# Differential attention stage: the order of VectorE's weight combinations and score minima

**Profiler page.** The page is one execution under the profiler, slowest core; times in us unless marked ns, Lnnn a source line. Parts: engine busy times, 40 slices in busy tenths (PEclk is TensorE's granted clock), DMA queues, the critical chain, the costliest instruction groups (busy, mean ns, idle before and its releaser), DMA issues. The chain is left out here.

```text
span 1887.7 us, 28473 instructions
## 1 busy us (share of the span) xinstructions
PE 1633.7 (87%) x8308; PEld 1207.1 (64%) x8308; DVE 1138.0 (60%) x1947; ACT 732.8 (39%) x1947; POOL 1043.9 (55%) x1927
## 2 busy tenths in 40 slices
PE   6869889899888968888999988998988975489999
PEld 1247657576666736676877766876776754366886
DVE  2469677676776635776756978665786753125521
ACT  2333223232232323556655655665554653210000
POOL 4658667767666536787456887556578633200000
PEclk9889999999999979999999999999998996689999
DMA  8764576656548341321025222223233013154441
GB/s 292 251 190 131 165 232 196 207 164 213 188 144 277 118 132 60 90 84 51 23 79 154 82 75 66 68 84 101 88 92 112 24 59 120 56 156 144 145 134 58
DMA packets 169628, 241.00 MB, mean 128 GB/s; under 512 B 15393, under 2 KB 82090, under 8 KB 169458
## 3 DMA queue, kind: packets, MB, share of 16 engines
q1 hardware_dynamic: 137970, 205.55, 34.5%
q10 hardware_dynamic: 28432, 25.21, 4.2%
q0 software_dynamic: 3072, 8.43, 1.1%
HBM read 211.37 MB, written 27.76 MB: 127 GB/s over the span
## 5 line engine op out<-in xcount | busy, mean ns | idle before, releaser
L589 POOL TENSOR_TENSOR s_ring<-s_ring,s_q_row 128x1024 f32<-128x1024 f32 x128 | 316.0, 2485 | 48.7 <-DMA s_ring<-in_cache_k 45.1
L1064 PE MATMUL s_z<-g_w_hi,s_h_hi 128*128 128x512 f32 x512 | 228.4, 446 | 22.3 <-DVE s_h_lo L963 15.8
L1606 PE MATMUL s_z<-g_w_hi,s_h_hi 128*128 128x512 f32 x512 | 225.1, 440 | 24.8 <-DVE s_h_lo L1501 14.3
L1066 PE MATMUL s_z<-g_w_hi,s_h_lo 128*128 128x512 f32 x512 | 206.8, 404 | 0.0
L1065 PE MATMUL s_z<-g_w_lo,s_h_hi 128*128 128x512 f32 x512 | 205.4, 401 | 0.0
L1608 PE MATMUL s_z<-g_w_hi,s_h_lo 128*128 128x512 f32 x512 | 205.2, 401 | 0.0
L1607 PE MATMUL s_z<-g_w_lo,s_h_hi 128*128 128x512 f32 x512 | 204.5, 399 | 0.0
L1350 ACT ACTIVATE s_p<-s_sc,s_neg_max 128x1024 f32<-128x1024 f32 (+4 forms) x192 | 167.0, 874 | 77.0 <-DVE s_neg_max L1531 49.6
L1655 PE MATMUL s_o<-s_v,s_aT 128*128 128x128 f32 x1088 | 168.7, 298 | 15.5 <-ACT s_aT L1331 15.4
L1655 PEld LDWEIGHTS s_o<-s_v,s_aT 128*128 128x128 f32 x1088 | 147.2, 204 | 52.8 <-ACT s_aT L1331 49.2
L963 DVE TENSOR_TENSOR s_h_lo<-g_hT,s_h_hi 128x512 fp32r<-128x512 f32 x128 | 159.0, 1281 | 6.6 <-ACT s_h_hi L854 4.0
(11 more groups left out here) (241 smaller groups left out, 3561.0 us busy)
## 6 DMA issues: line engine op xcount, KB each, us to landing
s_ring<-in_cache_k SPq DMA_DIRECT2D x256, 256.0 KB, 3.0
s_ring<-in_cache_v SPq DMA_DIRECT2D x256, 256.0 KB, 2.9
w_raw<-in_w_in SPq DMA_DIRECT2D x8, 2048.0 KB, 9.8
x_in<-in_x_prompt SPq DMA_DIRECT2D x16, 512.0 KB, 7.0
s_table<-c_rope_ret ACTq DMA_DIRECT2D x64, 128.0 KB, 3.4
s_w_raw<-in_w_in ACTq DMA_DIRECT2D x32, 256.0 KB, 3.6
u_scratch<-s_gate POOLq DMA_DIRECT2D x32, 256.0 KB, 2.6
s_u_in<-u_scratch SPq DMA_DIRECT2D x16, 512.0 KB, 4.8
```

The costliest lines, as they stand in the source:

```text
L589: pool.tensor_tensor(slot[:], slot[:], bc(R.q_row[:].unsqueeze(1), [P, 2, 512]), ALU.mult).then_inc(R.keys_times_q, 1)
L1064: pe.matmul(b[:], hi[:, c, :], g.w_hi[:, wc, :], start=(wc == 0), stop=False)
L1066: last = pe.matmul(b[:], lo[:, c, :], g.w_hi[:, wc, :], start=False, stop=(wc == DC - 1))
L1606: pe.matmul(z_bank[:], hi[:, c, :], g.w_hi[:, wc, :], start=(wc == 0), stop=False)
```

**Old kernel.**

| | before |
|---|---|
| median of three runs | 1890.08 us |
| profiled execution, its own time | 1889.52 us |
| its span | 1887.7 us |
| PE busy | 1633.7 us (87%) |
| DVE busy | 1138.0 us (60%) |
| ACT busy | 732.8 us (39%) |
| POOL busy | 1043.9 us (55%) |

**Computes.**

```python
def diff_attend(q, q_pos, k, k_pos, v, lam):
    s = jnp.einsum('bqhcd,bkhcd->bhcqk', q, k).astype(jnp.float32) * (DH_DIFF ** -0.5)
    mask = k_pos[None, :] <= q_pos[:, None]
    s = jnp.where(mask[None, None, None], s, NEG_INF)
    p = jax.nn.softmax(s, axis=-1)
    a = p[:, :, 0] - lam * p[:, :, 1]
    return jnp.einsum('bhqk,bkhe->bqhe', a, v.astype(jnp.float32))
```

**Change tried.** In slots whose block c has over eight key blocks, VectorE's second combination stood behind the first map's minima of block a and one split of h. It now stands directly behind the first combination. No instruction is added or removed, and the other engines' queues are as they were.

```diff
@@ -1576,13 +1576,12 @@
                     gate_output(c - 1)
                 if is_block(c):
                     find_coef(c)
-                    combine(c, 0)
+                    for u in range(len(units_of(c % NT))):
+                        combine(c, u)
                 if is_block(a):
                     find_bias(a, 0)
                 if s + 1 < TILES:
                     split_h(2 * s + 2)
-                if is_block(c) and len(units_of(c % NT)) > 1:
-                    combine(c, 1)
                 if is_block(a + 1):
                     split_qk(a + 1)
                 if s < TILES:
```

**After the run.** Slower: a run takes 0.7% more time than it did.

With the change the kernel takes 1904.08 us (median of six runs, 1898.79 to 1909.61), against 1890.11 us before in the same comparison: ratio 1.007, 95% interval 1.0044 to 1.0097, so 0.7% or 14 us slower. The profiled execution took 1903.68 us, with a span of 1901.9 us.

What follows compares the result with a forecast made beforehand. Only waits could change, through the chain from VectorE's minima over ScalarE's exponential and copy to TensorE's product. Losses of 8 and 10 us less a 14 us gain made net 4 us slower: 1894 us, range 1872 to 1920.

Steps and rivals of the forecast that it cites:

- The change acts on waits alone: 32 differential-stage slots: same VectorE instructions reordered, only waits change; the chain behind the minima starts up to 1.61 us later.
- The 16 slots with a narrow second part: Differential-stage slots with a second part of at most four key blocks: lose 0.5 us each, 8 us.
- Eight wide slots (13 to 16 key blocks) without a slow combination: Wide differential-stage slots without a slow second combination: lose 1.2 us each, 10 us.
- Eight wide slots with a slow combination: Wide differential-stage slots with a slow second combination, such as 3.10 us: gain 1.7 us each, 14 us.
- the likeliest class: Whole kernel: time within 1% of the kernel before, chance 0.57.
- The rival of 1928 us: All 32 windows start later by the median 1.20 us, 38 us; chance of slower by over 1%: 0.29.

Runs made afterwards that it cites:

- The extra minimum: One VectorE minimum added per slot with over eight key blocks to the kernel before, ahead of or behind the next block's minima: 1897.13 us ahead, 1895.25 us behind.

**Why the prediction was right in its outcome and wrong in a term.**

The main cause of the 14 us is a chain across engines that starts later; it accounts for some 5 to 8.5 us of them. VectorE's second combination, 0.35 to 1.3 us where nothing disturbs it, now runs ahead of the next block's minima. ScalarE's exponential needs those minima, ScalarE's copy of the turned weights stands behind the exponential in its queue, and TensorE's product needs the copy. TensorE's wait for that copy grew from 15.4 to 27.1 us over the differential stage. A delay of like length in the new combination's place, with the combination left where it was, lengthened the undisturbed slot of 14 key blocks in the first head from 14.65 to 15.63 us, exactly as the change did; put behind the minima it left it at 14.64. Over 18 slots of the first three heads (those with over eight key blocks, without the six of 14 to 16 in heads 2 and 3) the sum was 282.85 us before, 290.57 with the change and with the delay ahead, and 285.93 with the delay behind. With the copy put ahead of the exponential the changed kernel took 1896.5 us and not 1904.1, TensorE's wait for the copy was 13.1 us, and the old order with the same early copy was only 1.5 us faster.

Point by point:

- *The change acts on waits alone, and the chain behind the minima is what it delays.* Right. Forecast was up to the combination's length a slot; in the undisturbed slot of 14 blocks it was 0.98 us for a combination of 1.01.
- *The 16 slots with a narrow second part (9 to 12 key blocks) lose 0.5 us each, 8 us.* They lost 8.0 us in the traces, but that the sum fits is luck: nothing with 9 key blocks, 2.4 us in one slot of 10, and a gain of 0.6 us in one of 11.
- *Eight wide slots (13 to 16 key blocks) without a slow combination lose 1.2 us each, 10 us.* Without the six slots of 14 to 16 blocks in heads 2 and 3 there are nine (the last block of all has no next one to measure to), and they lost 1.7 us in all. The term was too large: in the first three heads the loss is 0.5 to 1.0 us where the change made TensorE wait for the copy or wait longer, and next to nothing where it did not. The slot of 13 blocks in the first head has a 0.88 us combination moved, shows no such wait before or after, and went from 15.44 to 15.49 us. In the slot of 15 blocks the 1.15 us combination used up slack first: no wait before, 0.45 us after, and 15.78 to 16.31 us. In the last head gains and losses of about 2 us lie beside each other, which no run explains.
- *Eight wide slots with a slow combination gain 1.7 us each, 14 us.* This step failed, in number and in sign. In the trace before four second combinations of the 16 wide slots took over 2 us (3.10, 3.39, 3.11 and, in the last block, 2.29), not eight. And the forecast took a 3.10 us combination for something that its place caused and that would go away. Moving it did gain in that slot: the slot of 14 blocks in the second head went from 22.22 to 16.03 us and its like in the third from 19.52 to 17.01. The next slots lost it: 16.28 to 22.78 and 15.53 to 22.07 us. The slots of 14, 15 and 16 blocks of these two heads lost 5.2 us together instead of gaining.
- *Sum +4 us, 1894 us, within 1%.* The time is 1904.08 us, 0.7% slower: inside the range and in the likeliest class, but the sum was 10 us short. Part of this is luck: the failed gain put it some 19 us too low, and the overstated loss of the other wide slots some 8 us too high. The rival of 1928 us took all 32 slots at the full 1.20 us, and only some pay it.

What the slow combinations are can be read from the trace: a VectorE instruction with two SBUF inputs beside GpSimd instructions that read SBUF. With GpSimd's products of cached keys cut to 8 of 512 columns in that stage, none of the six slots of 14 to 16 blocks in heads 2 and 3 shows one. The Trainium skill, "SBUF — State Buffer", section "Who interferes with whom", says that such a pair contends for an interface that both share and that the one that comes first holds it for its whole instruction; by that rule a combination is blocked or blocks by its phase to GpSimd, and moving it changes which. The trace agrees that whole instructions are waited for (6.54 us against 1.28 undisturbed). On who holds it the row shows less: the combination's record starts at 1155.99, before the product's 1156.08, and it still waited.

How the 14 us divide is settled only roughly. For the chain there are 4.8 us (the delay ahead alone, by medians; only 1.9 of them against the same delay behind, with intervals that overlap), 7.6 us (given back by the early copy) and 8.5 us (what the new order costs when GpSimd's products are small; 7.8 us in the traces of that pair, in slots with over eight key blocks, where the full kernels show 14.9). The rest is seen above all in the six slots where combinations meet GpSimd, 5.2 us, and is read from one execution of each kernel. That those meetings cost the new order more on average than the old one was not shown: with the early copy the old order had such a slot of 22.31 us too, and the two orders differed by 1.5 us in all.

**What to carry to other kernels.**

Before moving an instruction forward in an in-order queue, ask what it now stands in front of: here the minima released ScalarE and through it TensorE, while TensorE turns the second combination's weights only after the first two groups, and in its old place the combination ran in time that VectorE otherwise idled. In undisturbed slots the price is not the length of the moved instruction but what is left of it after the slack at the chain's end (0.05 us of 0.88, 0.53 of 1.15 and 0.98 of 1.01 in three undisturbed slots of one head), so look there in several slots. A sum over slots that fits may hide errors that cancel. And an instruction stretched by another engine is a matter of phase: do not count it as saved by moving it, look at the neighbouring slots as well.

**What the runs showed of the hardware that was not expected.**

- VectorE's combination of 1024 columns took 6.54 us beside two products and a gate scaling that GpSimd ran back to back (1156.08 to 1161.44), and ended 1.1 us after the last of them: it waited for the whole series, not for one instruction. The split of q, 0.41 us undisturbed, took 2.59 us in the same way.
- The extra minimum with one SBUF input took 0.27 to 1.21 us by its width in all 32 places, at either spot, while two-input instructions of the same traces were stretched (a combination of 768 columns took 3.10 us with the delay ahead, 1.01 undisturbed).
- Cutting GpSimd's products in the differential stage took 40 us off the kernel with the old order (1892.4 to 1851.9 us), far more than the slow combinations of the slots of 14 to 16 key blocks in heads 2 and 3 account for (two of 3.1 and one of 3.4 us, against 1.0 to 1.3 undisturbed). TensorE's wait for the combinations of that stage fell from 60.9 to 40.8 us, and in the traces about 25 us of the gain are in slots with up to eight key blocks (351.0 to 325.8 us), which the change does not touch. What makes those slots shorter was not tried.
